# The last down product in pieces of 256 columns over two PSUM banks, copied by two engines, and three small moves in the mixers

### What does this kernel compute?

```python
h = x
for layer in range(DEPTH):
    hn = rmsnorm(h, norm_mix[layer])
    mix = mixer_ab(...) if layer % 2 == 0 else mixer_cd(...)   # projections, heads, output projection
    h = h + mix
    h = h + hier_moe(rmsnorm(h, norm_ffn[layer]), ...)
return rmsnorm(h, norm_final)

# hier_moe: the weights of all 32 experts are used
for e in range(MOE_EXPERTS):
    hid = jax.nn.silu(xf @ w_gate[e]) * (xf @ w_up[e])
    y = y + combine[:, e:e + 1] * (hid @ w_down[e])
```

### What does the change do?

In the last quad of each layer a down half of 512 columns is now made as two pieces of 256 columns, one in bank 0 and one in bank 1. ScalarE copies the piece of bank 0, VectorE that of bank 1, and the combine product waits for both. In the mixers: the low part of unit 5 of layer 1 is made by GpSimd instead of VectorE; in layer 0 the square root of the head norms comes after the taps of the convolution instead of before three splits; and the output products of layer 0 wait for the last projection's copy only where they first write the banks it read. Two semaphores are merged into one to make room for a new one.

```diff
             def quad(...):                      # ScalarE
+                wide = 256 if last else 512
-                sc.activation(Y[:, 0:512], bank[0][:, :], ACT.Copy).then_inc(sems.of("y"), 1)
+                sc.activation(Y[:, 0:wide], bank[0][:, 0:wide], ACT.Copy).then_inc(sems.of("y"), 1)
                 if last:
                     left_squares(layer)
                 wait_down()
-                sc.activation(Y[:, 512:1024], bank[1][:, :], ACT.Copy).then_inc(sems.of("y"), 1)
+                right = bank[0][:, 256:512] if last else bank[1][:, :]
+                sc.activation(Y[:, 512:512 + wide], right, ACT.Copy).then_inc(sems.of("y"), 1)
...
+                dve.wait_ge(*main.count("down0", n0 + NQ - 1))        # VectorE
+                v.tensor_copy(Y[:, 256:512], bank[1][:, 0:256]).then_inc(y_copied, 1)
                 for b in range(NB):
                     dve.wait_ge(left_acc, NB * layer + b + 1)
                     add_experts(b, 0).then_inc(left_added, 1)
+                _, _, d_n, d_done = experts_of[layer][NQ - 1][2][QE - 1]
+                dve.wait_ge(d_done, d_n)
+                v.tensor_copy(Y[:, 768:1024], bank[1][:, 256:512]).then_inc(y_copied, 1)
                 n_extra = dve.value_load(xid[0:1, XB:XB + 1], min_val=0, max_val=XB)
...
+                def last_down_half(n, weights, finish):               # TensorE
+                    for c in range(2):
+                        for r in range(QE):
+                            w = weights[2][r].rearrange("p (c n) -> p c n", c=2)
+                            for i in range(2):
+                                ins = mm(bank[i][cols_of[r], n * 256:(n + 1) * 256], HT[:, c, cols_of[r]],
+                                         w[:, c, n * 512 + i * 256:n * 512 + (i + 1) * 256], start=c == 0, stop=c == 1)
+                            if n == 1 and c == 1:
+                                finish(ins, 2, r)
+                    if n == 0:
+                        ins.then_inc(main.of("down0"), 1)
...
                 def combine_half(..., last=False):
                     pe.wait_ge(*sems.count("y", at, n))
+                    if last:
+                        pe.wait_ge(y_copied, 2 * layer + n + 1)
...
+            s = plan1[5][2]                                           # GpSimd, after the memset of A
+            pool.wait_ge(hi_ready, OUT1 + unit_count(5))
+            pool.tensor_tensor(ring_lo[:, s, :], ring[:, s, :], ring_lo[:, hi_at[5], :].bitcast(F32), ALU.subtract)                .then_inc(pool_ready, 1)
...
-            for n in (2, 3, 4, 5):                                    # VectorE
+            for n in (2, 3, 4):
                 unit_low(n)
...
                 if n == 11:                                           # ScalarE, layer 0
-                    head_rms(0)
+                    head_rms(0, squares_only=True)
...
                 if n == 12:
                     for j in range(NH):
                         ...                                           # the taps
+                    head_rms(0)
...
-            pe.wait_ge(copied0, 12)                                   # TensorE, output products of layer 0
+            pe.wait_ge(copied0, 11)
...
+                        if start and k == 0 and b == 1 and first == 0:
+                            pe.wait_ge(copied0, 12)
```

More of the change, by code:

```diff
@@ L402, in hybrid_trunk @@
         s5_act, s5_dve, tab_ready = sem("s5_act"), sem("s5_dve"), sem("tab_ready")
-        cz_ready, bz_ready, bct_psum = sem("cz_ready"), sem("bz_ready"), sem("bct_psum")
+        spread_ready, bct_psum = sem("spread_ready"), sem("bct_psum")
+        y_copied = sem("y_copied")
         bct_ready, pool_ready = sem("bct_ready"), sem("pool_ready")
@@ L726, in left_squares, with head_rms @@
                                          scale=1.0 / D))
-            def head_rms(k):
-                if k == 0:
+            def head_rms(k, squares_only=False):
+                if squares_only:
                     act.wait_ge(num_psum, 4)
@@ L735, in head_rms @@
                             a.add(sc.activation(SQ[:, b, h], HN[:, b, h], ACT.Square, accum_out=s5[:, 21, j:j + 1]))
-                    a.wait()
-                else:
+                    return
+                a.wait()
+                if k == 1:
                     act.wait_ge(hss_ready, 5)
@@ L1221, in step_phases @@
                         v.tensor_scalar(CZ[:, k].rearrange("p j (a s) -> p j a s", a=2)[:, :, g, :], cnat[k],
-                                        chmask[:, g:g + 1], None, ALU.mult).then_inc(cz_ready, 1)
+                                        chmask[:, g:g + 1], None, ALU.mult).then_inc(spread_ready, 1)
             def decay_factors():
@@ L1285, in input_factors @@
                             half = slice(64 * g, 64 * g + 64)
-                            v.tensor_copy(BZ[half, 2 * t + k, :, g, :], bb(t, k)[half]).then_inc(bz_ready, 1)
+                            v.tensor_copy(BZ[half, 2 * t + k, :, g, :], bb(t, k)[half]).then_inc(spread_ready, 1)
             def output_factors():
@@ L1763, in project_split @@
                 if g == 0:
-                    pe.wait_ge(lo_ready, LATE + unit_count(n))
+                    if n == 5:
+                        pe.wait_ge(pool_ready, 3)
+                    else:
+                        pe.wait_ge(lo_ready, LATE + unit_count(n))
                     pe.wait_ge(xt_split, 5)
@@ L1892, in down_half, with combine_half @@
                         ins.then_inc(sems.of("down0"), 1)
-                def combine_half(n, sems, at, start, stop, signal):
+                def combine_half(n, sems, at, start, stop, signal, last=False):
                     pe.wait_ge(*sems.count("y", at, n))
+                    if last:
+                        pe.wait_ge(y_copied, 2 * layer + n + 1)
                     for b in range(NB):
@@ L1922, in last_down @@
                     pe.wait_ge(left_in, 16 * QE * (layer + 1))
-                    down_half(0, main, weights, finish)
+                    last_down_half(0, weights, finish)
                     pe.wait_ge(*main.count("q", at))
-                    combine_half(0, main, at, False, True, signal)
+                    combine_half(0, main, at, False, True, signal, True)
                     for r in range(QE):
                         wait_loaded(2, r)
-                    down_half(1, main, weights, finish)
-                    combine_half(1, main, at, False, True, signal)
+                    last_down_half(1, weights, finish)
+                    combine_half(1, main, at, False, True, signal, True)
                 def prepare(i):
                     if i == 2:
-                        pe.wait_ge(cz_ready, 4)
+                        pe.wait_ge(spread_ready, 4)
                         for k in range(2):
@@ L1939, in prepare @@
                     if i == 4:
-                        pe.wait_ge(bz_ready, 8)
+                        pe.wait_ge(spread_ready, 4 + 8)
                         for t, k in ((1, 0), (1, 1), (0, 0), (0, 1)):
```

### Where does the old version spend its time?

The page is one execution under the profiler, slowest core; times in us unless marked ns, Lnnn a source line. Parts: engine busy times, 40 slices in busy tenths (PEclk is TensorE's granted clock), DMA queues, the critical chain, the costliest instruction groups (busy, mean ns, idle before and its releaser), DMA issues.

```text
span 705.4 us, 13456 instructions
## 1 busy us (share of the span) xinstructions
PE 604.4 (86%) x5881; PEld 434.4 (62%) x5881; DVE 304.1 (43%) x702; ACT 190.3 (27%) x275; POOL 96.0 (14%) x69
## 2 busy tenths in 40 slices
PE   8999999999977595968699999999999797656974
PEld 6999997865544253544298877888655345342541
DVE  3711277681352316630279999766711110110103
ACT  4545365602200000004354122666000000000004
POOL 4887600000000000150000135000000000000000
PEclk9999999999998898989999999999999989989998
DMA  9989565899999999999982762679799999999993
GB/s 281 338 230 397 211 241 220 297 371 424 419 422 420 419 419 421 419 422 411 354 288 73 289 237 69 256 300 387 298 421 421 419 421 419 421 420 419 420 406 143
DMA packets 71384, 240.96 MB, mean 342 GB/s; under 512 B 15612, under 2 KB 40216, under 8 KB 47768
## 3 DMA queue, kind: packets, MB, share of 16 engines
q1 hardware_dynamic: 70312, 238.44, 86.4%
q10 hardware_dynamic: 1008, 1.59, 0.6%
HBM read 238.96 MB, written 1.05 MB: 340 GB/s over the span
## 4 chain that ended last, share of the span: by engine, by line
PE 38%; SPq 30%; DVE 15%; DMA 12%; issue 3%; ACT 1%; DVEq 0%; ACTq 0%
SPq L541 22%; PE pair L2042 10%; PE pair L1866 5%; PE pair L1786 5%; SPq L539 5%; DMA ring<-in_moe_w_gate_dram 4%; DMA ring<-in_moe_w_up_dram 4%; DMA ring<-in_moe_w_down_dram 3%; PE pair L1887 3%; PE pair L1851 3%; SPq L544 2%; DVE XN L1629 2%; PE bank L1786 2%; PE pair L1754 2%; PE pair L1898 1%
## 5 line engine op out<-in xcount | busy, mean ns | idle before, releaser
L1866 PE MATMUL pair<-ring,arena 128*32 128x256 f32 x1392 | 140.7, 427 | 40.0 <-DMA ring<-in_moe_w_up_dram 17.8
L1866 PEld LDWEIGHTS pair<-ring,arena 128*32 128x32 f32 x1392 | 73.0, 122 | 78.8 <-issue 61.3
L1374 DVE TENSOR_TENSOR arena<-arena,pair 128x256 f32<-128x256 f32 x16 | 6.7, 421 | 233.0 <-PE pair L1866 232.9
L1866 PE MATMUL pair<-arena 128*32 128x256 f32 x304 | 75.5, 440 | 9.4 <-DMA ring<-in_moe_w_up_dram 7.3
L759 ACT ACTIVATE arena<-pair 128x512 f32<-128x512 f32 x16 | 9.6, 598 | 215.6 <-PE pair L1887 215.6
L1887 PE MATMUL pair<-ring,arena 128*32 128x512 f32 x328 | 58.5, 595 | 5.9 <-DVE arena L1366 4.3
L1851 PEld LDWEIGHTS pair<-arena,XN 128*128 128x128 f32 x512 | 58.4, 192 | 6.9 <-issue 5.8
L1851 PE MATMUL pair<-arena,XN 128*128 128x128 f32 x512 | 61.4, 278 | 0.9 <-DVE arena L1348 0.9
L644 POOL TENSOR_TENSOR ring_lo<-ring,hi_parts 128x1024 fp32r<-128x1024 f32 x23 | 58.2, 2536 | 22.8 <-ACT hi_parts L826 22.4
L2042 PE MATMUL pair<-hi_parts 128*128 128x256 f32 x208 | 59.4, 286 | 1.4 <-DVE ring_lo L1063 1.2
L826 ACT ACTIVATE hi_parts<-ring 128x1024 fp32r<-128x1024 f32 x42 | 43.8, 1055 | 28.3 <-PE pair L2042 15.9
(11 more groups left out here) (480 smaller groups left out, 1206.8 us busy)
## 6 DMA issues: line engine op xcount, KB each, us to landing
ring<-in_moe_w_gate_dram SPq DMA_DIRECT2D x48, 1024.0 KB, 24.4
ring<-in_moe_w_up_dram SPq DMA_DIRECT2D x39, 1024.0 KB, 26.1
ring<-in_moe_w_down_dram SPq DMA_DIRECT2D x36, 1024.0 KB, 26.3
ring<-in_ab_w_in_dram SPq DMA_DIRECT2D x14, 1024.0 KB, 11.2
arena<-in_moe_w_down_dram SPq DMA_DIRECT2D x11, 1024.0 KB, 18.8
arena<-in_moe_w_up_dram SPq DMA_DIRECT2D x11, 1024.0 KB, 25.5
ring<-in_cd_w_in_dram SPq DMA_DIRECT2D x10, 1024.0 KB, 12.2
arena<-in_moe_w_gate_dram SPq DMA_DIRECT2D x8, 1024.0 KB, 27.0
```

Source lines behind the costliest of these rows:

```text
L1866: ins = mm((up_ps if k else gate_ps)[cols_of[r], :], XG[:, c, cols_of[r]], w[:, c, :], start=c == 0, stop=c == KC - 1)
```

### How long did it take before?

| what | value |
|---|---|
| time, median of 3 runs | 706.74 us (704.61 to 708.35) |
| the profiled execution | 707.32 us, span 705.4 us |
| TensorE busy (PE) | 604.4 us, 86% |
| VectorE busy (DVE) | 304.1 us, 43% |
| ScalarE busy (ACT) | 190.3 us, 27% |
| GpSimd busy (POOL) | 96.0 us, 14% |
| DMA | 240.96 MB, mean 342 GB/s |
| GpSimd, subtraction of 128x1024 | 2536 ns mean |
| down product, 128x512 record | 595 ns mean |
| ScalarE, split of 128x1024 | 1055 ns mean |

### What was expected?

Bounds: the serial chain after each layer's last down weights land; in the mixers, nearly always busy TensorE, waiting briefly for VectorE or ScalarE. Terms -0.2 + 0.5 - 0.05, about +0.3 us, gave 707.0 us; range 704.8 to 711.0.

### What happened to the run time?

Change in run time: +0.20%.

The changed kernel took 707.43 us (median of 22 runs, 705.75 to 710.48) against 706.25 us before (22 runs, 704.61 to 708.88): the ratio is 1.0020, with a 95% interval of 1.0010 to 1.0029. The medians stand 1.2 us apart; by the ratio the changed kernel is slower by some 1.4 us, 0.7 to 2.0.

The account below looks back on a forecast made before the run.

Parts of the forecast that it names:

- The copy was to be 0.2 us shorter in each layer: Each layer's end: two pieces copied at once, about 0.40 us each, replace a 0.60 us ScalarE copy, gaining 0.2 us.
- VectorE's stay at the end of layer 1: Layer 1's end: VectorE stays for the right copy until 696.4, branch and products follow; 0.5 us later instead of 0.2 earlier.
- TensorE's earlier start on layer 0's output products: Layer 0's mixer: TensorE's 0.69 us wait goes, but the gain is given back at the head transposes, thirty products later.
- Moving unit 5's low part to GpSimd: Layer 1's mixer: GpSimd takes about 4.8 us; VectorE's operation with both inputs in SBUF starts when it did.
- The square root behind the taps: Layer 0's mixer: frees ScalarE for 1.5 us, but the third split and the taps wait for TensorE's buffers.
- The strongest way to be slower, strips that no longer overlap: Down halves: successive pieces in one strip make each half 3.5 instead of 1.75 us, 713 us in all; slower 21%.

### Why the forecast held, and what it missed

**The outcome.** The changed kernel took 707.43 us against 706.25 us before, 0.7 to 2.0 us more; no change had been forecast, 707.0 us. The main causes are two waits of about the same size, both in layer 1. First, VectorE now has to stay for a copy at the end of the last down half, so that its other work there comes behind it: the residual add starts 4.61 us after that half's start instead of 3.91. Second, a table load of ScalarE, which ran under VectorE's last sum, now comes behind it: the mixer's second part, from the issue of layer 1's first expert load to the first quad's gather, takes 88.62 us instead of 87.85. Against these 1.47 us stand gains of 0.05, 0.10 and 0.17 us elsewhere; the sum is +1.15 us, within the measured interval. In the traces both losses reach the end: from the first expert load of layer 1 to the end of the program it is 301.9 us instead of 300.5, and 300.3 with the right half and the waits ahead of layer 1's square root as they were. That 707.0 came so near 707.43 is in part luck. The forecast of the change itself was +0.3 us, outside the measured 0.7 to 2.0, and it was added to 706.74, the median of three runs, where 22 runs gave 706.25.

**The copy was to be 0.2 us shorter in each layer: half as much.** The pieces were copied in 0.38 us (ScalarE) and 0.42 us (VectorE), side by side, instead of 0.60 us. But the combine product started 0.13 us after the later copy's end (694.42 - 694.29), where it was 0.05 us, and so came 2.67 us after the half's start instead of 2.75. Layer 0's residual add gained 0.10 us (3.81 us after the half's start instead of 3.91).

**VectorE's stay at the end of layer 1 was to cost 0.5 us net: right in kind, and mis-sized.** It cost 0.70 us. The forecast let the branch take 0.6 us from the copy's end. Instead the two products that follow the branch start 1.3 us after the start of the operation ahead of it, whether that is a copy (693.85 to 695.15 in the changed kernel) or an add (693.46 to 694.75 before). So a short operation in front hides less of the branch, and 0.87 us of it lay behind the copy. With only a wait for the down half added to the old kernel, and neither pieces nor a second copy, the end took 4.55 us; with the right half put back it took 3.91 us. With the products put ahead of the copy it took 4.32 us. In that execution the left half came late and at half the clock for part of its length, so that the products ended after the right half did and the copy waited for them.

**TensorE's earlier start on layer 0's output products was to be given back at the head transposes: right.** The wait of 0.69 us for ScalarE's copy went, and one of 0.62 us for VectorE came thirty products later.

**Moving unit 5's low part to GpSimd was to bring nothing: nearly right.** VectorE's first operation with two SBUF inputs was to start when it did before. It started 1.6 us earlier (4.87 us after the first S5 product instead of 6.47), but lasted 2.11 us instead of 0.68, up to 0.56 us behind the end of GpSimd's 4.92 us instruction. Of the 2.3 us of work taken from VectorE a gain of 0.17 us was left.

**The square root behind the taps was to be neutral: true in layer 0 (29.77 us for the stretch that holds it, 29.82 before), and the step that failed for layer 1.** The forecast weighed only where layer 0's call moved. The helper that holds the square root was rewritten, and so layer 1's call also waits for ScalarE's own earlier steps, in front of its wait for VectorE's last sum. The steps that the added wait is for were done (ScalarE had stood idle for 2.19 us), but with both waits ahead of the square root the 1.28 us table load came behind both, and with the one for VectorE alone it comes ahead of it. The traces do not say why. Putting that wait back to layer 0 alone moved the load back (458.05, ahead of the sum at 459.46) and the stretch from 88.62 to 87.84 us. The sum of the forecast had no term for these 0.8 us. On the load's length the Trainium skill, "ScalarE: Activation LUTs", section "What ACT_TABLE_LOAD costs", states about 1283 ns for every set, and the traces have 1.28 us.

**The strongest way to be slower, strips that no longer overlap, did not happen.** It would have made a down half 3.5 us long. The first copy behind the half started 2.10 us after the half's start, as before (693.85 - 691.75 and 696.04 - 693.94). Here two successive 256-column pieces in one strip kept the other strips as busy as one 512-column piece.

**What stays open.** The times of single kernels do not follow these stretches well. The kernel with ScalarE's added wait taken out of layer 1 again should have been about 0.5 us above before, and took 1.4 to 4.0 us more. In its trace the stretch from layer 1's first expert load to the end does what was expected (301.2 us instead of 300.5). The excess is over before layer 0's last down half starts, in code that this edit leaves alone. Part of it is TensorE's clock. From the windows of the profile (PE, PEld, DVE, ACT and POOL busy, PEclk, DMA share, GB/s), the kernel before:

```profile
60.00:70.00 10.00, 10.00 (x78) 9.35 (x78) 3.24 (x9) 6.23 (x10) 6.60 (x4) 1.00 1.03 413
```

and the kernel without the added wait:

```profile
60.00:70.00 10.00, 10.00 (x65) 9.35 (x64) 3.24 (x9) 6.33 (x10) 5.42 (x3) 0.83 1.03 411
```

The granted clock of 0.83 is a mean of its two levels, 2.4 and 1.2 GHz, in a stretch in which TensorE was busy throughout, and the head transposes then started at 116.06 us instead of 114.25. The old kernel with one wait added near its end had the same dip (0.83) and started them at 115.82 us, so the dip is no matter of the mixer's code. A second part lies between the transposes and layer 0's last down half, which took 229.6 to 230.7 us in five of the nine profiled executions (229.70 in the changed kernel) and 232.1 to 232.6 in the other four (232.55 in the kernel before, 232.33 in the one without the added wait). So it does not part these two, but it parts the kernel before from the changed one. This part goes with the clock too: between 210 and 220 us the granted clock was 0.83 in the five and 0.66 to 0.75 in the four. That the clock makes this part of the time was not tested. Six of the nine executions had the first dip; whether a kernel has it more often than another is not shown.

### What carries over to other kernels?

An engine that takes half of a copy on the critical chain is also bound to be there: list what it did in that time, the branch included, and ask whether all of it still fits. Here 0.1 us saved on the chain cost 0.7 us of work pushed behind it. When a helper is split, compare the waits of every caller, not only of the one that moves: here one more wait ahead of an activation with a new table moved a 1.28 us load out of another engine's shadow.

### What did the runs show of the hardware that was not expected?

- Ahead of layer 1's square root ScalarE's table load ran before the wait when that was the only one, and behind both when there were two: at 456.76, before the sum at 458.17, in the old kernel, against 455.95, after the sum at 455.18, in the changed one. With the second wait alone taken out of the changed kernel it ran at 458.05, before the sum at 459.46.
- With VectorE's value load and branch between them, an operation starts 1.30 us after the start of the one ahead, whether that is an add of 0.69 us (0.61 us idle) or a copy of 0.42 us (0.87 us idle).
- TensorE's granted clock dropped to a mean of 0.83 between 60 and 70 us in six of the nine profiled executions and stayed at 1.00 in three. The head transposes then started at 115.66 to 116.18 us instead of 114.19 to 114.40, which is as much as the whole change.
